# Another tile order in the front, and a layer norm's statistics laid across partition groups

## What was changed

The halo's three tiles are taken as the fourth group, and tiles 12 to 15 as the fifth and last before the context. The halo's v projections move into the last group, behind its u projections. The schedule asks for the next group's preparation later in the last group, and puts what is left of the convolution, without its last elementwise part, ahead of the first attention products.

The sums over channels are taken for four runs of 103 tokens, each on 32 partitions of its own, so that the 14 operations of the chain have 103 columns and not 410. Two products a block with a selecting matrix in f32, of four matmuls of 103 columns each, then bring mean and reciprocal root back to 128 partitions, and ScalarE copies them from PSUM into `mean` and `rsd`. The new buffers lie where `gt2b` lies, whose load is moved behind the last use of them.

```diff
-GROUPS = [(0, 4), (4, 4), (8, 4), (12, 4), (16, 3)]
+GROUPS = [(0, 4), (4, 4), (8, 4), (16, 3), (12, 4)]
+TILES = [t0 + j for t0, n in GROUPS for j in range(n)]
+QW = 103
...
+def quarters(b):
+    return [min(QW * j, CBLOCKS[b][1] - QW) for j in range(4)]
...
-            steps = (ks + qs + us if g < 2 else us + ks + qs) + [("v", t0 + j) for j in range(ntl)]
+            vs = [("v", t0 + j) for j in range(ntl)]
+            if g < 3:
+                steps = (ks + qs + us if g < 2 else us + ks + qs) + vs
+            elif g == 3:
+                steps, halo_vs = us + qs + ks, vs
+            else:
+                steps = us + halo_vs + ks + qs + vs
...
-            if prep and k % every == 0:
+            if prep and k % every == 0 and (g < len(GROUPS) - 1 or k > 6):
...
-            if g >= len(GROUPS) - 1 and conv and conv[0] and conv[0][0] in ("convr", "convt"):
-                pops = 3 if conv[0][0] == "convr" else 2
+            if g >= len(GROUPS) - 1 and conv and conv[0] and conv[0][0] in ("uload", "convs", "convt"):
+                pops = 2
...
-                        conv = loads + conv + [None] * max(0, 6 - len(conv))
-                    conv += [("conv", b, c) for c in range(4)] + [("convs", b)] + [("convr", b, i) for i in range(3)] + [("convt", b, c) for c in range(4)]
+                        conv = loads + conv + [None] * max(0, (6 if g < len(GROUPS) - 1 else 2) - len(conv))
+                    conv += [("conv", b, c) for c in range(4)] + [("convs", b), ("convr", b), ("convm", b), ("convb", b)]
+                    conv += [("convt", b, c) for c in range(4)]
...
-    out += [("qprep", 0), ("qprep", 1), ("qk", 0), ("qk", 1)] + [x for x in conv if x]
+    out += [x for x in conv if x and x[0] != "convt"]
+    out += [("qprep", 0), ("qprep", 1), ("qk", 0), ("qk", 1)] + [x for x in conv if x and x[0] == "convt"]
...
# TensorE, convs
-                            mm = T.matmul(ps[:, 0:n], ones[:], src[:, c, 0:n], start=(c == 0), stop=(c == 3))
+                            for j, o in enumerate(quarters(b)):
+                                mm = T.matmul(ps[32 * j:32 * j + 32, 0:QW], ones[:, 0:32], src[:, c, o:o + QW],
+                                              start=(c == 0), stop=(c == 3))
...
# TensorE, new
+                elif kind in ("convm", "convb"):
+                    b = step[1]
+                    ps, sm, count = proj_bank(step)
+                    q.wait_ge(sm, count)
+                    q.wait_ge(v_w4, 6)
+                    q.wait_ge(v_ln, LN * b + (1 if kind == "convm" else 14))
+                    for j, o in enumerate(quarters(b)):
+                        mm = T.matmul(ps[:, o:o + QW], pick[:, j, :], lnq[0 if kind == "convm" else 1][:], start=True, stop=True)
+                    mm.then_inc(p_mb if kind == "convm" else p_rb, 1)
...
# TensorE, ahead of the first qk
-                        q.wait_ge(v_ln, LN * (NCB - 1) + 3)
+                        q.wait_ge(a_rb, NCB)
...
# ScalarE, new
+                elif kind in ("convm", "convb"):
+                    b = step[1]
+                    n = CBLOCKS[b][1]
+                    dst, made, done = (mean, p_mb, a_mb) if kind == "convm" else (rsd, p_rb, a_rb)
+                    q.wait_ge(made, b + 1)
+                    q.wait_ge(v_ln, LN * b)
+                    A.copy(dst[:, 0:n], proj_bank(step)[0][:, 0:n]).then_inc(done, 1)
...
# VectorE, one of the 14 operations
-                    V.scalar_tensor_tensor(tm[0][:, 0:n], tm[0][:, 0:n], -0.5, rsd[:, 0:n], ALU.mult, ALU.mult).then_inc(v_ln, 1)
+                        V.scalar_tensor_tensor(lnq[2][:], lnq[2][:], -0.5, lnq[1][:], ALU.mult, ALU.mult).then_inc(v_ln, 1)
...
# SyncE
-                    for n, dst in enumerate((gt1b, gt2b)):
-                        S.dma_start(out=dst[:], in_=bmodG_d[n * D:(n + 1) * D].partition_broadcast(128)).then_inc(d_gt[n], 16)
+                    S.dma_start(out=gt1b[:], in_=bmodG_d[0:D].partition_broadcast(128)).then_inc(d_gt[0], 16)
+                elif step == ("oload", 0):
+                    q.wait_ge(v_ln, LN * NCB)
+                    q.wait_ge(a_rb, NCB)
+                    S.dma_start(out=gt2b[:], in_=bmodG_d[D:2 * D].partition_broadcast(128)).then_inc(d_gt[1], 16)
```

More of the change, by code:

```diff
@@ L71, in front_tiles @@
         return [NT, NT + 1]
-    return list(range(GROUPS[g][0], GROUPS[g][0] + GROUPS[g][1]))
+    first = sum(n for _, n in GROUPS[:g])
+    return list(range(first, first + GROUPS[g][1]))
 def group_of(i):
@@ L307, in build @@
         gt1b = sb(r, "gt1b", [128, D], F32)
+        GT2_LO = (r.cur + 31) // 32 * 32
         gt2b = sb(r, "gt2b", [128, D], F32)
@@ L320, in build @@
         g2T = sb(r, "g2T", [128, 8], F32)
+        r = Region(GT2_LO, GT2_LO + 4096)
+        lnq = [sb(r, f"lnq{i}", [128, QW], F32) for i in range(4)]
+        pick = sb(r, "pick", [128, 4, 128], F32)
         r = Region(Y_END, K_END)
@@ L428, in build @@
             sem("a_" + n) for n in ("c", "cr", "ssq", "q", "sg", "v", "etab")]
+        p_mb, p_rb, a_mb, a_rb = [sem(n) for n in ("p_mb", "p_rb", "a_mb", "a_rb")]
         a_cvb, a_sqb, a_yc, a_ex, a_ssq2, a_std2, a_xn2, a_hh = [
@@ L455, in build @@
                 USES += [("s1",) + step[1:], ("s2",) + step[1:]]
+            elif step[0] in ("convm", "convb"):
+                USES.append(step)
             elif step[0] in ("k", "q", "v", "kc", "vc"):
@@ L463, in emptied @@
                 return v_ln, LN * use[1] + (1 if use[0] == "s1" else 3)
+            if use[0] in ("convm", "convb"):
+                return (a_mb if use[0] == "convm" else a_rb), use[1] + 1
             return {"k": v_k, "q": a_q, "u": v_u, "v": a_v, "kc": v_kc, "vc": v_vc}[use[0]], NTH[use]
@@ L578, in pe @@
                     t = step[1]
-                    g = group_of(t)
+                    g = group_of(TILES.index(t))
                     j, h = t - GROUPS[g][0], h_buf(g)
@@ L593, in pe @@
                     q.wait_ge(v_mod, 2)
-                    q.wait_ge(v_w4, 1)
+                    q.wait_ge(v_w4, 6)
                     q.wait_ge(d_u4, 128 * (b + 1))
@@ L605, in pe @@
                     b = step[1]
-                    n = CBLOCKS[b][1]
                     for use, made, src, done in ((("s1", b), a_cvb, cvb, p_s1), (("s2", b), a_sqb, sqb, p_s2)):
@@ L871, in dve @@
                     q.wait_ge(d_g, 16)
+                    V.memset(pick[:], 0.0).then_inc(v_w4, 1)
+                    q.wait_ge(v_w4, 1)
+                    for j in range(4):
+                        V.memset(pick[32 * j:32 * j + 1, j, :], 1.0).then_inc(v_w4, 1)
                     V.tensor_tensor(w4[:].rearrange("p a s n -> p (a s) n"), id4[:].unsqueeze(1).broadcast_to([128, 128, 32]),
@@ L935, in dve @@
                 elif kind == "convs":
-                    b = step[1]
-                    n, s0 = CBLOCKS[b][1], LN * b
+                    b, s0 = step[1], LN * step[1]
                     q.wait_ge(p_s1, b + 1)
-                    V.tensor_scalar(mean[:, 0:n], proj_bank(("s1", b))[0][:, 0:n], 1.0 / 512, None, ALU.mult).then_inc(v_ln, 1)
+                    q.wait_ge(a_mb, b)
+                    V.tensor_scalar(lnq[0][:], proj_bank(("s1", b))[0][:, 0:QW], 1.0 / 512, None, ALU.mult).then_inc(v_ln, 1)
@@ L940, in dve @@
                     q.wait_ge(v_ln, s0 + 1)
-                    V.tensor_tensor(rsd[:, 0:n], mean[:, 0:n], mean[:, 0:n], ALU.mult).then_inc(v_ln, 1)
+                    q.wait_ge(a_rb, b)
+                    V.tensor_tensor(lnq[1][:], lnq[0][:], lnq[0][:], ALU.mult).then_inc(v_ln, 1)
                     q.wait_ge(v_ln, s0 + 2)
                     q.wait_ge(p_s2, b + 1)
-                    V.scalar_tensor_tensor(rsd[:, 0:n], proj_bank(("s2", b))[0][:, 0:n], 1.0 / 512, rsd[:, 0:n],
+                    V.scalar_tensor_tensor(lnq[1][:], proj_bank(("s2", b))[0][:, 0:QW], 1.0 / 512, lnq[1][:],
@@ L945, in dve @@
                                            ALU.mult, ALU.subtract).then_inc(v_ln, 1)
                     q.wait_ge(v_ln, s0 + 3)
-                    V.tensor_scalar(rsd[:, 0:n], rsd[:, 0:n], EPS, None, ALU.add).then_inc(v_ln, 1)
+                    V.tensor_scalar(lnq[1][:], lnq[1][:], EPS, None, ALU.add).then_inc(v_ln, 1)
                     q.wait_ge(v_ln, s0 + 4)
-                    q.wait_ge(a_yc, 4 * b)
-                    V.tensor_scalar(tm[1].bitcast(I32)[:, 0:n], rsd.bitcast(I32)[:, 0:n], -0.5, 1597463007.0,
+                    V.tensor_scalar(lnq[3].bitcast(I32)[:], lnq[1].bitcast(I32)[:], -0.5, 1597463007.0,
@@ L960, in dve @@
-                    q.wait_ge(v_ln, s0 + 2)
-                    V.scalar_tensor_tensor(root[:, 0:n], tm[0][:, 0:n], 1.5, tm[1][:, 0:n], ALU.add, ALU.mult).then_inc(v_ln, 1)
+                    b = step[1]
+                    for i in range(3):
+                        s0 = LN * b + 5 + 3 * i
+                        root = lnq[1] if i == 2 else lnq[3]
+                        q.wait_ge(v_ln, s0)
```

(9 more changed lines are left out.)

## The computation

```python
h  = modulate(rms_norm(x, g_norm1), sh1, sc1)
hc = modulate(rms_norm(ctx, g_norm1), csh1, csc1)
q, k, v, a, g = jnp.split(h @ w_in, SPLITS, axis=-1)
k_c, v_c = jnp.split(hc @ w_in[:, D_ATTN:3 * D_ATTN], 2, axis=-1)
y_na = neighbourhood_attention(heads(q), heads(k), heads(v), k_c, v_c, key_tok, bias)
# conformer_conv(a, g, ...):
u = a * jax.nn.sigmoid(g)
u = depthwise_conv(u, conv_w, conv_b)      # depthwise, width 31, over tokens
mu = jnp.mean(u, axis=-1, keepdims=True)   # over the 512 channels
var = jnp.mean((u - mu) ** 2, axis=-1, keepdims=True)
y_cv = silu((u - mu) * lax.rsqrt(var + EPS) * ln_g + ln_b)
x = x + gt1 * (jnp.concatenate([y_na, y_cv], axis=-1) @ w_out)
# then the channel-mixing half: norm, conv_ffn with a 2816 wide hidden layer, final norm
```

## Baseline

| what | value |
|---|---|
| median of 3 runs | 1011.84 us (1006.66 to 1105.85) |
| the profiled execution: time | 1011.14 us |
| the profiled execution: span of the slowest core | 1010.0 us |
| PE busy | 872.1 us, 86% of the span |
| DVE busy | 705.3 us, 70% |
| ACT busy | 540.2 us, 53% |
| chain that ended last, share of PE | 65% |
| chain that ended last, share of DVE | 13% |

### Profiler output for the unedited kernel

One profiled execution on the slowest core, in us unless ns is written; L12 is line 12 of the kernel. 1 busy time (PEld: TensorE's weight loads), 2 busy tenths in 40 slices (PEclk: granted clock), 3 DMA queues, 4 the chain that ended last, 5 costly groups with the idle time before them and its releaser, 6 DMA issues.

```text
span 1010.0 us, 20286 instructions; the slowest of 8 cores (1000.9 to 1010.0 us)
## 1 busy us (share of the span) xinstructions
PE 872.1 (86%) x6812; PEld 499.2 (49%) x6884; DVE 705.3 (70%) x1104; ACT 540.2 (53%) x877; POOL 411.2 (41%) x513
## 2 busy tenths in 40 slices
PE   0279999898666887979997999999999999999984
PEld 0234444345335766864554555555555555555542
DVE  4355475666586588754997877877866866866787
ACT  1023334334358777966666555555555555555764
POOL 3012122132012222300007757766756856754774
PEclk9999999999778899999999999999999999999997
DMA  8996242332355866913412415124214213400223
GB/s 168 168 203 160 71 114 76 81 93 44 105 110 75 127 82 94 122 34 120 142 45 50 66 21 79 27 37 59 32 22 69 38 17 38 63 11 1 84 100 152
DMA packets 58726, 80.78 MB, mean 80 GB/s; under 512 B 6145, under 2 KB 43265, under 8 KB 58626
## 3 DMA queue, kind: packets, MB, share of 16 engines
q0 software_dynamic: 42208, 41.76, 29.0%
q1 hardware_dynamic: 16418, 37.73, 12.3%
HBM read 99.38 MB, written 8.39 MB: 107 GB/s over the span
## 4 chain that ended last, share of the span: by engine, by line
PE 65%; DVE 13%; issue 8%; ACT 8%; DMA 4%; POOL 1%; DVEq 0%; another core or an unknown queue 0%; ACTq 0%; POOLq 0%
PE psbig L707 13%; PE psbig L714 13%; PE psbig L728 13%; PE psbig L516 11%; ACT sb_pT L790 4%; DMA sb_wmS<-w_mod 4%; PE psbig L633 4%; PE psbig L675 3%; PE psbig L601 3%; PE psbig L646 2%; DVE sb_xm L1061 1%; DVE sb_gl L1049 1%; ACT sb_gl L825 1%; PE psbig L557 1%; DVE sb_xm L1023 1%
## 5 line engine op out<-in xcount | busy, mean ns | idle before, releaser
L1140 POOL TENSOR_TENSOR sb_vl<-sb_vl,sb_v 128x410 f32<-128x410 f32 (+3 forms) x114 | 128.2, 1125 | 227.9 <-DVE sb_vl L1055 227.5
L707 PE MATMUL psbig<-sb_h2T,sb_wupg 128*128 128x412 bf16 (+3 forms) x912 | 172.7, 333 | 10.3 <-DVE sb_gl L1052 10.3
L714 PE MATMUL psbig<-sb_h2T,sb_wupv 128*128 128x412 bf16 (+3 forms) x912 | 172.8, 333 | 0.0
L728 PE MATMUL psbig<-sb_wdn,sb_hid 128*128 128x512 bf16 x663 | 158.4, 379 | 7.5 <-POOL sb_hid L1147 2.9
L516 PE MATMUL psbig<-sb_hT,sb_win 128*128 128x512 bf16 (+3 forms) x655 | 132.6, 354 | 15.8 <-DMA sb_win<-w_in 4.0
L1147 POOL TENSOR_TENSOR sb_hid<-sb_sl,sb_vl 128x410 bf16<-128x410 f32 (+3 forms) x114 | 127.4, 1118 | 24.8 <-POOL sb_vl L1140 24.3
L790 ACT ACTIVATE sb_pT<-psbig 128x896 bf16<-128x896 f32 (+1 forms) x136 | 118.1, 904 | 31.4 <-PE psbig L633 29.0
L707 PEld LDWEIGHTS psbig<-sb_h2T,sb_wupg 128*128 128x128 bf16 x912 | 88.3, 98 | 83.2 <-issue 11.6
L825 ACT ACTIVATE sb_gl<-psbig,sb_fcb,sb_fcw 128x410 f32<-128x410 f32 (+3 forms) x114 | 77.0, 676 | 96.9 <-PE psbig L707 96.9
L714 PEld LDWEIGHTS psbig<-sb_h2T,sb_wupv 128*128 128x128 bf16 x912 | 88.8, 99 | 65.5
L1061 DVE TENSOR_TENSOR sb_xm<-psbig,sb_xm 128x1024 f32<-128x1024 f32 x96 | 115.8, 1215 | 1.5 <-PE psbig L728 1.5
(11 more groups left out here) (133 smaller groups left out, 1233.1 us busy)
## 6 DMA issues: line engine op xcount, KB each, us to landing
sb_xt<-x SPq DMA_DIRECT2D x19, 512.0 KB, 4.9
sb_wm<-w_mod POOLq DMA_DIRECT2D x16, 512.0 KB, 6.0
sb_xr<-x SPq DMA_DIRECT2D x16, 512.0 KB, 3.7
out<-sb_xm SPq DMA_DIRECT2D x16, 512.0 KB, 2.7
sb_wdn<-w_down POOLq DMA_DIRECT2D x22, 256.0 KB, 4.5
sb_wupg<-w_up POOLq DMA_DIRECT2D x32, 128.0 KB, 3.1
sb_wupv<-w_up POOLq DMA_DIRECT2D x32, 128.0 KB, 3.1
sb_bst<-btab SPq DMA_DIRECT2D x8, 448.0 KB, 4.9
```

Source lines behind the costliest of these rows:

```text
L707: mm = T.matmul(PS[bg][:, 0:no + 2], wupg[s][:, kc, i * 128:(i + 1) * 128], h2T[:, kc, o0:o0 + no + 2], start=(kc == 0), stop=(kc == 7))
L714: mm = T.matmul(PS[bg + 1][:, 0:no + 2], wupv[s][:, kc, i * 128:(i + 1) * 128], h2T[:, kc, o0:o0 + no + 2], start=(kc == 0), stop=(kc == 7))
L728: mm = T.matmul(PS[b0 + half][:, :], hid[:, i, t * 128:(t + 1) * 128], wdn[s][:, i, half * 512:(half + 1) * 512], start=(i == 0), stop=(i ...
L1140: G.tensor_tensor(vl[k][:, 0:no], vl[k][:, 0:no], v2[k][:, 0:no], ALU.add).then_inc(g_va, 1)
```

## Timing with the edit

The edit cost 1.4% of the run time.

The changed kernel took 1025.34 us (median of 4 runs, 1024.06 to 1027.17) against 1010.92 us before: ratio 1.0145, 95% interval 1.0111 to 1.0179. It is slower, by about 15 us.

The account below looks back on a forecast made before the run. TensorE was taken to bound the whole span, VectorE's chain the front's tail. Savings of 10, 3 and 4 us (17), against 4 for f32 products and 5 of new waiting, gave 8 us less: 1001 us, range 990 to 1012.

Parts of the forecast that it names:

- What bounds the tail of the front: At the front's tail VectorE's chain sets the end; TensorE waits 6.59, 5.33 and 3.32 us there for it.
- The short waits: TensorE's short waits at the front's tail, such as 1.39 and 0.89 us, about 4 us more; most were to go.
- The size of the shorter operations: VectorE's chain: twelve of fourteen operations save about 0.31 us each, 3.8 us a block, 19 us over five blocks.
- The f32 products that bring mean and root back to 128 partitions: On TensorE, 40 f32 matmuls add 3 to 10 us, half in waiting time, so 4 us is charged.
- the credit for the reordering: Full-width products beside the fourth block's chain remove the 6.59 us wait and most short ones, 10 us, and lowered clock, 3 us.
- the sum: Over the whole kernel: 17 us saved against 4 for f32 products and 5 of new waiting, 8 us less.
- The second: The narrow fourth group prepares four full tiles on VectorE with little for TensorE to do: 5 us of new waiting.
- The lowered clock: Behind the longest tail wait, 255 to 270 us, mean granted clock is 0.66; its going was to save 3 us.
- Ahead of attention 4 of 8.65 us: Of the 8.65 us ahead of attention 4 go; it still waits for the last chain and a copy.
- The last line of the sum: For the whole kernel: 8 us less, stated as a time of 1001 us.
- The rival in the prediction: Narrow group waits 8 us, f32 products and broadcast root ahead of attention cost 12, against 17 saved: 1013 us.

## Looking back

### Why the prediction was wrong

A gain of 8 us was forecast, to 1001 us with a range of 990 to 1012, and a loss of 15 us came. The main cause is the tile order with its schedule: with it alone, and the old normalisation, the kernel took 1028.75 us, 19 us more than before; with the new normalisation alone and the old order it took 1005.98 us, ratio 0.9978. In the new order the halo's narrow group stands between full groups, and two things make TensorE wait that the old order covered: the preparation of four full tiles during the narrow group, and the gather of block 3, the DMA copies that bring shifted rows of u to the buffer that its convolution reads.

- What bounds the tail of the front: waits of 6.59, 5.33 and 3.32 us on VectorE's chain. This was right. The shorter chain alone, in the old order, made 2.98, 2.52 and 3.45 us of them. The short waits were put at about 4 us; on the slowest core before they were 6.6 us, from 190 us on.
- The size of the shorter operations: 0.31 us less each was forecast. They went from 587 to 267 ns, 0.32 us, and VectorE has 20 us less to do, with 19 forecast. The Trainium skill, "VectorE: DVE Perf Modes", in the section on the TRN2 errata, gives (N+151)/0.96 ns for an f32 `tensor_tensor` add of N columns, measured there at 512 and 2048. An estimate by it is 584 ns for 410 columns and 265 ns for 103; the `tensor_tensor` operations of the chain took 583 and 266 ns, so the trace agrees.
- The f32 products that bring mean and root back to 128 partitions: 3 to 10 us were forecast, 4 of them on the path. A product of four matmuls measured 0.87 us, so ten are 8.7 us, near the upper bound; shorter sums take back about 2.5 us. In bf16 a product took 0.18 us, 6.9 us less for ten. That brought attention 4.2 us forward, and the kernel's time stayed the same within about 5 us. The Trainium skill, "FP8 and Floating Point Precision", section TensorE Precision Notes, says that true f32 takes four passes through the array. By that an estimate from the 512-column bf16 product (eight matmuls in 1.73 us) is 0.17 us for a matmul of 103 columns, and the trace has 0.22.
- The step that failed is the credit for the reordering: the 6.59 us wait and most short ones (10 us) and the lowered clock behind them (3 us) were booked as going because full-width products stand beside the fourth block's chain. The short chain alone removed most of that in the old order, where TensorE's waits from block 1 to attention fell from 21.8 to 10.8 us, so the order had little left to win, and it brought two losses. The first was not in the sum at all: block 3's convolution moved into the last group, whose last u now ends only 7 us of TensorE's work ahead of it, while its gather takes some 11.6 us from that u. With that gather left out the changed kernel was 6.3 us faster. The same edit gave 6.5 us on the kernel with the halo's v projections put back into the narrow group, and 6.2 us on the one in which the preparation of the last group's tiles works on an eighth of their columns. The diff itself helped to make this wait, with a gap of two steps behind the gather in place of six. An estimate: the four projections that the larger gap adds are 7.1 us at 1.8 us each (three took 5.34 us), more than the 5.68 us waited. That was not run, nor is it known what it would push towards attention.
- The second was in the sum with 5 us: the narrow group prepares four full tiles with little for TensorE to do. With that preparation cut to an eighth of its columns 7.2 us went, between 3 and 12 by the intervals, so that it cost is shown and that 5 was too small is not. Without the preparation and the gather, 13.3 of the order's 17 us are gone; 3.5 us stay unexplained, no more than the intervals leave open.
- The lowered clock was counted as a gain and was a loss too. Between block 1 and attention TensorE waited 23.7 us in the changed kernel against 10.8 us with the new normalisation in the old order, and the lower clock cost 6.5 us against 1.7, here counted over its busy time alone (medians of the 8 cores). Together that is 17.7 us, all but 0.2 of the difference of these two in that stretch. Before the change it was 21.8 and 4.4 us: in place of the 12 us that the sum took off waits and clock, 4 were added.
- Apart from two of the f32 products, nothing in the sum stood for the time ahead of block 1 of the convolution, which began 4.0 us later than before. 1.6 us of fills on VectorE lie there; the rest was not looked into.
- Ahead of attention 4 of 8.65 us were to go. The two waits there are 1.65 and 4.98 us in the changed kernel, 2 us less, and 2.52 and 3.45 us with the new normalisation in the old order.
- The last line of the sum is off by itself too: 8 us less than the 1010 us of before is 1002 us, not 1001.
- The rival in the prediction, 1013 us, had the narrow group with 8 us in it, which was near what was measured, but no gather, and it fell 12 us short.

### What to carry to other kernels

Moving a narrow group between full ones moves everybody's cover: for each step that waits, count the work of the bounding engine that now lies between it and what it waits for, and do this for the copies between buffers too, which the profile of before shows without any wait. A group with little work for the bounding engine is badly placed where the next group's preparation is full. And where a change has a part that removes work and a part that reorders, build each alone first: here one was worth -2 us, in an interval that holds 0, and the other +19.

### What the runs showed of the hardware

- Eight copies from buffer to buffer of 109.5 KB, issued by SyncE, took 9.27 us to issue; the eight on GpSimd's queue took 4.41 us. From issue to landing a copy took a median of 4.1 us and 4.6 us. Over the gather the DMA engines were mostly 70 to 90% busy (tenths in 40 slices of 225 to 260 us), so whether the issuing or the bytes set its length is not shown:

```profile
DMA  0000000000000000000489898997771000000000
```

- An f32 matmul of 103 columns is two instructions in the trace and 0.22 us, against one instruction and 0.05 us for the bf16 one.
- Five small fills for the selecting matrix stand on VectorE ahead of a tile that TensorE needs. They occupy 1.6 us there; the code has them in every kernel with the new normalisation:

```profile
88.58 0.48 DVE L915 MEMSET sb_pick<- 128x512 f32 x1
89.22 0.90 DVE L918 MEMSET sb_pick<- 1x128 f32 x4
```

  The first convolution product started at 109.0 us with the new normalisation in the old order, and at 105.4 us before. On one core TensorE's wait for that tile (`sb_hT`) was 2.38 us against 0.66 before; the rest of the 3.6 us was not looked into.
- An earlier start of attention is not always kept to the end. With the halo's v projections put back into the narrow group attention started 5 us earlier and the kernel was 1.3 us faster by its ratio (2.0 us in the profiled execution); what takes the rest stays open.
